# Grouped expert layers of a two-layer trunk: the group loop unrolled, the next gather moved into the current group, the combine summed in PSUM

### What does this kernel compute?

```python
def hier_moe(xn, w_group, b_group, w_router, b_router, w_gate, w_up, w_down):
    """Top-1 expert group, then top-2 experts inside that group; gate = p_group * renormalised p_expert."""
    ...
    combine = jnp.einsum('tk,tke->te', weights, jax.nn.one_hot(expert_id, MOE_EXPERTS, dtype=f32))
    y = jnp.zeros((t, d), f32)
    for e in range(MOE_EXPERTS):
        hid = jax.nn.silu(xf @ w_gate[e]) * (xf @ w_up[e])
        y = y + combine[:, e:e + 1] * (hid @ w_down[e]).astype(f32)
    return y.astype(xn.dtype).reshape(bsz, s, d)

def reference(...):
    h = x
    for layer in range(DEPTH):
        ...
        h = h + mix
        h = h + hier_moe(rmsnorm(h, norm_ffn[layer]), moe_w_group[layer], moe_b_group[layer],
                         moe_w_router[layer], moe_b_router[layer], moe_w_gate[layer],
                         moe_w_up[layer], moe_w_down[layer])
    return rmsnorm(h, norm_final)
```

### Which lines change?

The loop over the 8 groups is unrolled on SyncE, ScalarE, VectorE and TensorE. The gather of the next group stands on TensorE between the up projection and the hidden transposes of the current one, and the 14 keep-warm matmuls that stood behind the transposes are gone. The transposes of the weighted one-hot move from behind the gate projection to behind the hidden transposes. The down projection writes banks 0 and 1. The combine writes banks 4 to 7, which accumulate over all 8 groups, so VectorE adds to H once per layer, and signals `h_ready` for the first 128 tokens before it adds the other 128.

```diff
DIFF
```

More of the change, by code:

```diff
@@ L948, in moe, with onehot @@
                 slots, base = moe_use[layer]
-                def one(i, sems, n0, first, wait_up, routing=False):
+                by_slot = lambda t, b: t[:, b].rearrange("p (r j) -> p r j", j=CAP)
+                def onehot(i, sems, first):
                     at = bass.ds(i * QE + first, QE)
@@ new lines, in moe @@
+                u_at = 2 * QE - 1
+                n0 = NQ * layer
+                onehot(0, main, 0)
+                choice_weights(layer)
+                gathered(main, n0)
+                for i in range(NQ):
+                    weighted(i, main, n0 + i, 0)
+                    if i + 1 < NQ:
+                        onehot(i + 1, main, 0)
+                    if i == 0:
+                        further_lists(layer)
+                    hidden(main, n0 + i, lambda: dve.wait_ge(done[slots[u_at]], i + base[u_at]))
+                    if i + 1 < NQ:
+                        gathered(main, n0 + i + 1)
+                    transposed(main, n0 + i)
+                    if i == 0:
@@ L990, in one @@
[L990 to L997, removed]
+                        hv = H[:, b, n * 512:(n + 1) * 512]
@@ L998, in moe @@
+                        ins = v.tensor_tensor(hv, hv, bank[4 + 2 * b + n][:, :], ALU.add)
+                    return ins
                 with dve.If(n_extra > 0):
+                    sems = extra[layer]
+                    dve.wait_ge(main.of("acc_psum"), NB * (layer + 1))
+                    add_experts(0)
+                    add_experts(1).then_inc(main.of("added"), 1)
                     with dve.Fori(0, XQ) as i:
-                        one(i, extra[layer], 0, E, lambda: dve.wait_ge(xdone[layer], 3 * i + 2))
@@ new lines, in moe @@
+                        add_experts(1).then_inc(sems.of("added"), 1)
+                    dve.wait_ge(*sems.count("added", XQ - 1))
+                    for k in range(4):
+                        ins = v.memset(bank[4 + k][:, :], 0.0)
+                    ins.then_inc(sems.of("added"), 1)
+                    dve.wait_ge(sems.of("added"), len(DVE_EVENTS) * XQ + 1)
+                for b in range(NB):
+                    dve.wait_ge(main.of("acc_psum"), NB * layer + b + 1)
+                    add_experts(b).then_inc(h_ready, 1)
@@ L1470, in moe, with gather @@
                 slots, base = moe_use[layer]
[L1472 to L1475, removed]
+                n0 = NQ * layer
+                cols_of = [slice(r * CAP, (r + 1) * CAP) for r in range(QE)]
+                xc = XN[:, :, :].rearrange("p b (q c) -> p b c q", c=KC)
+                hc = HID.rearrange("p (q c) -> p c q", c=2)
+                def gather(sems, at):
+                    pe.wait_ge(*sems.count("onehot", at))
                     for c in range(KC):
@@ L1480, in one @@
                         if c % 4 == 3:
-                            ins.then_inc(sems.xg_psum, 1)
-                    for k in range(2):
-                        for r in range(QE):
[L1485 to L1497, removed]
-                                ins = tp(bank[1][:, b * P:(b + 1) * P], SW[:, b], ident[:, :])
-                            ins.then_inc(sems.q_psum, 1)
@@ L1507, in one, with down @@
+                def down(sems, at, wait_loaded, finish):
+                    pe.wait_ge(*sems.count("ht", at))
                     for r in range(QE):
@@ L1535, in moe @@
                     with pe.Fori(0, XQ) as i:
-                        one(i, extra[layer], 0,
-                            lambda k, r: pe.wait_ge(xloaded[layer], 48 * QE * i + 48 * QE) if k == 0 and r == 0 else None,
-                            lambda ins, k, r: ins.then_inc(xdone[layer], 1) if r == QE - 1 else None)
+                        sems = extra[layer]
+                        wait_loaded = lambda k, r: pe.wait_ge(xloaded[layer], 48 * QE * i + 48 * QE) \
+                            if k == 0 and r == 0 else None
+                        finish = lambda ins, k, r: ins.then_inc(
+                            sems.of(("gate_psum", "up_psum", "down_psum")[k]), 1) if r == QE - 1 else None
+                        gather(sems, i)
+                        gate_or_up(0, sems, i, wait_loaded, finish)
+                        gate_or_up(1, sems, i, wait_loaded, finish)
+                        transposes(sems, i)
+                        down(sems, i, wait_loaded, finish)
+                        combine(sems, i, True, True,
+                                lambda ins, b: ins.then_inc(sems.of("acc_psum"), 1) if b == NB - 1 else None)
             pe.wait_ge(pool_step, 2)
```

193 lines of the change are left out of this document (116 added, 77 removed).

### What does the profiler show before the change?

The page is one execution under the profiler, slowest core; times in us unless marked ns, Lnnn a source line. Parts: engine busy times, 40 slices in busy tenths (PEclk is TensorE's granted clock), DMA queues, the critical chain, the costliest instruction groups (busy, mean ns, idle before and its releaser), DMA issues.

```text
span 847.0 us, 14631 instructions
## 1 busy us (share of the span) xinstructions
PE 732.3 (86%) x5989; PEld 549.3 (65%) x5989; DVE 386.7 (46%) x851; ACT 176.3 (21%) x238; POOL 121.1 (14%) x84
## 2 busy tenths in 40 slices
PE   8866997978998999898799868689989989998985
PEld 6856887874766575566587656467947665755662
DVE  4495769566122112212229999964561221222122
ACT  4541333541011101100211111253210111011012
POOL 5462451140000000000002253500000000000000
PEclk9987999979999999999999989889999999999998
DMA  9986232507999999999993221214279999999992
GB/s 290 253 242 264 101 150 100 194 6 320 420 423 421 421 421 422 421 423 422 356 371 128 73 77 51 87 48 154 87 311 421 422 422 421 422 422 422 421 422 106
DMA packets 68158, 240.54 MB, mean 284 GB/s; under 512 B 15484, under 2 KB 40088, under 8 KB 43544
## 3 DMA queue, kind: packets, MB, share of 16 engines
q1 hardware_dynamic: 66968, 237.92, 72.1%
q10 hardware_dynamic: 1152, 2.11, 0.7%
HBM read 238.96 MB, written 1.05 MB: 283 GB/s over the span
## 4 chain that ended last, share of the span: by engine, by line
PE 44%; DVE 25%; DMA 23%; issue 5%; ACT 2%; SPq 1%; POOL 0%; DVEq 0%; POOLq 0%; ACTq 0%
DMA ring<-in_moe_w_down_dram 23%; PE pair L1478 7%; PE pair L1491 7%; PE bank L1513 7%; PE bank L1367 4%; PE pair L1568 3%; PE pair L1435 3%; PE bank L1435 2%; PE bank L1524 2%; DVE XN L1285 2%; PE pair L1395 2%; PE pair L1524 2%; DVE arena L1292 1%; DVE XN L1263 1%; SPq L391 1%
## 5 line engine op out<-in xcount | busy, mean ns | idle before, releaser
L1478 PE MATMUL pair<-arena,XN 128*128 128x128 f32 x512 | 126.1, 419 | 25.8 <-DVE arena L956 25.8
L1478 PEld LDWEIGHTS pair<-arena,XN 128*128 128x128 f32 x512 | 123.1, 335 | 37.6 <-DVE arena L956 37.6
L1491 PE MATMUL pair<-ring,arena 128*32 128x256 f32 x2048 | 117.2, 381 | 0.0
L1491 PEld LDWEIGHTS pair<-ring,arena 128*32 128x32 f32 x2048 | 63.4, 110 | 42.9 <-issue 2.7
L989 DVE TENSOR_TENSOR H<-H,bank 128x512 f32<-128x512 f32 x32 | 22.0, 688 | 133.3 <-PE pair L1524 133.3
L1367 PE MATMUL bank<-ones 128*128 128x128 f32 x580 | 72.6, 286 | 4.4 <-issue 3.3
L1367 PEld LDWEIGHTS bank<-ones 128*128 128x128 f32 x580 | 70.6, 202 | 5.1 <-issue 3.9
L487 POOL TENSOR_TENSOR ring_lo<-ring,hi_parts 128x1024 fp32r<-128x1024 f32 x26 | 62.1, 2398 | 64.2 <-ACT hi_parts L625 63.9
L969 DVE TENSOR_TENSOR arena<-pair,NW 128x512 f32<-128x512 f32 x32 | 22.1, 692 | 103.7 <-PE pair L1478 103.7
L1568 PE MATMUL pair<-hi_parts 128*128 128x256 f32 x208 | 62.3, 300 | 5.6 <-DVE XT_lo L1019 2.4
L1513 PE MATMUL bank<-ring,arena 128*32 128x512 f32 x512 | 58.3, 595 | 7.4 <-DMA ring<-in_moe_w_down_dram 7.4
(11 more groups left out here) (373 smaller groups left out, 1076.7 us busy)
## 6 DMA issues: line engine op xcount, KB each, us to landing
ring<-in_moe_w_gate_dram SPq DMA_DIRECT2D x64, 1024.0 KB, 11.5
ring<-in_moe_w_up_dram SPq DMA_DIRECT2D x64, 1024.0 KB, 17.6
ring<-in_moe_w_down_dram SPq DMA_DIRECT2D x64, 1024.0 KB, 19.6
ring<-in_ab_w_in_dram SPq DMA_DIRECT2D x14, 1024.0 KB, 10.2
ring<-in_cd_w_in_dram SPq DMA_DIRECT2D x10, 1024.0 KB, 12.4
ring<-in_ab_w_out_dram SPq DMA_DIRECT2D x4, 1024.0 KB, 12.8
ring<-in_cd_w_out_dram SPq DMA_DIRECT2D x4, 1024.0 KB, 9.7
H<-in_x_dram SPq DMA_DIRECT2D x2, 512.0 KB, 3.9
```

The lines of the kernel that those rows point to most:

```text
L1478: ins = mm(bank[c // 4][:, (c % 4) * P:(c % 4 + 1) * P], xc[:, b, c, :], S[:, b], start=b == 0, stop=b == NB - 1)
L1491: ins = mm(bank[2 + k][cols_of[r], 0:FF], XG[:, c, cols_of[r]], w[:, c, :], start=c == 0, stop=c == KC - 1)
```

### What were the times without the change?

| | |
|---|---|
| time, median of 3 runs | 851.12 us (847.83 to 857.91) |
| span of the profiled execution | 847.0 us |
| TensorE busy | 732.3 us (86%), 5989 matmuls |
| VectorE busy | 386.7 us (46%) |
| ScalarE busy | 176.3 us (21%) |
| DMA | 240.54 MB, mean 284 GB/s |
| chain that ended last | PE 44%, DVE 25%, DMA 23%, issue 5%, ACT 2%, SPq 1% |

### What happened to the run time?

The edit cost 0.78% of the run time.

The kernel with the change takes 856.29 us (median; 848.84 to 860.05) beside 849.61 us for the kernel before (845.83 to 857.91): a ratio of 1.0078, 95% interval 1.0058 to 1.0098. That is 6.7 us more, though the profiled execution has 25 us less of TensorE busy time.

A forecast was written before the change was run, and what follows sets the result against it. The prediction took the weight stream to bound both expert layers, leaving only the tail behind the last landing: 851.1 - 2.2 (earlier signal) + 4 (low clock) = 853. It predicted 852.5 us, 844 to 861.

The forecast's parts named there:

- Its base: Time of the kernel before from which the forecast was summed: 851.1 us.
- The weight stream bounds the expert layers, and less work on TensorE buys nothing: Both expert layers: DMA engines fully busy at 421 GB/s, so TensorE work taken away was hidden and gains nothing.
- about 23: Middle groups: TensorE, busy 26.5 of 30 us before, would be busy about 23.
- the ring: Weight slots holding one group; would absorb a few us of delay from the moved gather of a later group.
- The last weights land at about 407 us, where they landed before: Last group: the first gate projection frees the first slot, is left in place, so the landing stays at about 407 us.
- The sum: Whole kernel: 851.1 - 2.2 + 4 = 853 us, from the signal gain and the clock loss.
- The clock falls in the tail and costs 3 to 7 us: Last down projection and combine, 7.2 us at full clock: low clock loses 1.5 to 3.5 us per layer, 3 to 7 in all.
- TensorE's idle time before the last down weights: Last group, with neither next gather nor keep-warm: TensorE idle for about 5 us before the last down weights land.
- after 2 us of nothing: Profile reading behind the clock term: after 2 us without work, the clock was at 0.50 soon after work resumed.
- The earlier signal to the norm gives 1.1 us per layer: Behind each expert layer: additions for the first 128 tokens run as the last combine matmul ends; 1.1 us per layer, 2.2 in all.
- The strongest rival, a low clock through the whole tail and 864 us: Half clock through both layers' tails and at up projections, tail doubled: 864 us; slower by over 1% had chance 0.19.

### Why was the prediction right, and which terms it left out?

The main cause of the 6.7 us is TensorE's clock. It is low in the last down projection of each expert layer, because nothing keeps the engine busy before it. With 14 keep-warm matmuls put into each of the two waits of the last group, the changed kernel fell from 856.29 to 851.94 us, by 4.4 us; its ratio to the kernel before was 1.0078 and then 1.0026. The second cause is that unrolled code has a cost of its own: the kernel before with only its loops unrolled measured 1.0044 (1.002 to 1.0069), and the changed kernel with its middle groups in a loop again fell to 1.0033. With both edits it measured 1.0013 (0.9989 to 1.0036), which can't be told from no change.

The prediction was that the time would hardly move, to 852.5 us within 844 to 861, by a gain of 2.2 us at the signal to the norm and a loss of about 4 us to a low clock in the tail. The range held, but the size did not. It forecast 1.4 us more than its base, and 6.7 us more were measured. Its base, the median of three times, was 851.1 us, and 20 times give 849.6, so the time came out nearer to the forecast than the change did. That part is luck.

- **The weight stream bounds the expert layers, and less work on TensorE buys nothing.** Right. TensorE's busy time fell from 732.3 to 707.1 us and VectorE's from 386.7 to 348.4, and the time rose. (In the middle of the first expert layer TensorE was busy 166 of 200 us, 24.9 of 30, where the prediction said about 23.) DMA moved 419 to 422 GB/s in the 200 us stretches from 200 and from 630 us of both kernels. The down projections of the middle groups now wait 0.7 us each on VectorE's copy of the gathered tokens and not on their weights, and the ring absorbed that: the DMA rate did not drop.
- **The last weights land at about 407 us, where they landed before.** This step was missed: they landed at 408.9 us. From the first gather to the last down projection it took 224.5 and 224.1 us in the two layers before and 225.4 us in both layers after. The sum had no term for the code. All four kernels of this study with the groups unrolled have longer streams than all four with a loop: 225.4 to 225.8 us against 223.7 to 225.1 in the first layer, and 225.4 to 225.7 against 224.1 to 224.5 in the second. The kernel before, unrolled and not otherwise changed, took 3.7 us more by its ratio (849.5 x 0.0044). Its stream accounts for 1.0 + 1.4 = 2.4 us of that. Its extra 0.43 MB of instructions take 1.0 us in both layers together at 421 GB/s, so bytes alone do not explain even the 2.4 us. The other 0.9 us of the later landing lie ahead of the first gather, before the expert groups begin.
- **The clock falls in the tail and costs 3 to 7 us.** Right, in mechanism and size, though not in the wait it was read from. The last down projection went from 3.64 to 6.41 us in the first layer and to 5.34 us in the second, at a granted clock of 0.50 (1.2 GHz) for most of the first: 2.8 + 1.7 = 4.5 us. The combine behind it stayed at 3.70 us. The prediction put TensorE's idle time before the last down weights at about 5 us. The wait was 2.3 and 3.2 us, because the up projection ahead of it was slow itself: 6.31 and 5.34 us, behind waits of 4.11 and 3.40 us. And where it read a low clock "after 2 us of nothing", TensorE had waited 4.15 us, from 176.7 to 180.8 us. The kernel before, with only its keep-warm matmuls taken out, had last down projections of 5.34 us and measured 1.0035. The Trainium skill, TensorE: Matmul & The Clock Gate, Part 1, has it that the default state is throttled and activity releases the throttle. The trace agrees: the clock read 0.50 behind waits of 4.11 and 2.29 us, and 1.00 where short matmuls filled most of them.
- **The earlier signal to the norm gives 1.1 us per layer.** Half right. From the end of the last combine to the first square of the norm it was 1.7 us before and is 0.5 us after, in both layers: 1.2 us each. But behind the first expert layer TensorE goes from the combine into 36 keep-warm instructions of the next norm, and these, not the norm, end last: from combine end to the next mixer's first projection it was 10.9 us before and 10.7 after. So the signal pays in full only in the second layer, where the kernel ends: 1.2 us, not 2.2.
- **The sum.** The two profiled executions, 847.0 and 854.5 us long, differ by 7.5 us. The low clock in the two tails makes 4.5 of them and the longer streams 0.9 + 1.2 = 2.1. The end of the kernel gives back 1.2, and the stretch behind the first combine 0.2. The remaining 2.3 us were in no term of the sum: 0.9 us ahead of the first gather, and 1.4 us in the mixer between the expert layers. Most of that 1.4 is again a low clock: the 16 keep-warm matmuls of the routing, on the path there, took 5.45 us and not 3.82. The loop form without keep-warm in its tails has the same 5.45 us. The kernels with keep-warm in the tails have 3.82, but so has the kernel before without its keep-warm, so no run shows whether the change brings this on. The prediction had + 4 - 2.2. Its clock term was right, its signal term was 2.2 where 1.2 came, and the stream's 2.1 us had no term. Its direction, slower, rested on the clock.
- **The strongest rival, a low clock through the whole tail and 864 us,** did not come: the combine ran at full speed in both layers, and the last up projections, 6.31 and 5.34 us, were hidden in the wait for the down weights. What that rival expected of the up projections did come; it cost nothing.

What stays open is how the 3.7 us of the unrolled code divide, and how they add to the clock. Putting the loop back gave 3.1 us where the tail ran at the low clock and 1.7 us where it did not, the latter within the noise. Keep-warm gave 4.4 us in the unrolled form and 2.9 us in the loop form. Behind the last combine of the first layer TensorE branches over blocks that this run does not use and then waits for 3.3 to 4.9 us for nothing that the profile shows. In the profiled executions of the kernels before and after, some of the keep-warm matmuls were issued ahead of this wait; in the six other kernels all came behind it, and the way from combine end to the first projection was 12.5 to 13.4 us instead of 10.7 to 10.9. That happened with loops and without, so it goes with where the code lies or with the single execution, and no run here holds it fixed. The Trainium skill, Runtime: NRT & Kernel Launch, Instruction fetch mechanics, says that code is refilled in blocks of 16 KiB and that a taken branch can force a fetch of the target page. The first agrees with 0.41 MB in 25 packets, 16.4 KB each; the wait at the branch agrees with the second but was not tested by itself. The same section gives this as a reason to prefer full unrolling; here unrolling was slower by 0.44%, beside a weight stream that used all of the DMA engines.

### What carries over to other kernels?

Where transfers set the pace, as in these expert layers, taking work from a compute engine gained nothing and even cost something: look at what the engine runs right behind the last landing, and at what it does in the wait ahead of that. Keep-warm matmuls that buy nothing in every other group may earn their place in the last one alone. Count the code as a transfer of its own when a loop is unrolled beside a saturated stream, and measure the unrolling by itself.

### What did the hardware show that was not expected?

Unrolling by itself, with no change of order or of work, made the streamed stage 1.0 and 1.4 us longer, together more than twice the 1.0 us that the extra 0.43 MB take at the stream's rate. The gather matmuls did not answer to the clock: 32 of them took 7.9 us where the clock was 0.50 for most of the time (182.6 to 190.5 us of the kernel before) and 7.9 us at 1.00 throughout (344.0 to 351.9 us of the changed kernel). In both stretches the engine's weight loads, which run beside the matmuls, were busy nearly all the time. By contrast the down projection, 32 matmuls of 512 columns, took 3.64 us at 1.00 and 6.41 us mostly at 0.50.
